# Gated recurrence over the heads: state tiles of 64 tokens in place of blocks of 16, and the next head's projections issued between them

### What is the reference?

```
def _hgrn2(q, log_f, v, s0):            # L = 16, n = T // L blocks
    k = -jnp.expm1(log_f)               # k = 1 - f
    G = jnp.cumsum(log_f, axis=2)       # within a block
    q_dec = q * jnp.exp(G)
    k_inc = k * jnp.exp(-G)
    scores = jnp.where(causal, einsum(q_dec, k_inc), 0.0)   # within a block
    o_intra = einsum(scores, v)
    k_tail = k * jnp.exp(G_last - G)
    def step(S, inp):                   # S is 128 x 128
        o = einsum(qd, S)
        S = decay * S + einsum(kt, v)
        return S, o
```

### What does the change do?

A state now covers four blocks, 64 tokens (`QUAD`), so a head has 9 state steps: 8 for the prompt and 1 for the sample. The decays stay relative to blocks of 16. What the larger tile needs is a factor from one block to another inside the tile, and these factors are in a table `dfac` of 192 columns that DVE fills from the last column of each block's product (`band`). The keys exist in 13 blocks per tile (`kj`: of 4 + 1 + 2 + 3, for the four query blocks each the keys of its own and of earlier blocks, scaled to its start; the untouched blocks are zero), the keys of the increments (`kt`) are scaled to the tile's end, and a second query `ha_q` is scaled from the tile's start.

Scores: 4 matmuls per tile, 36 per head, each with 64 key columns as weights and 16 queries moving, into PSUM rows 0 to 63 or 64 to 127. Increments: one matmul per tile with 64 token rows as contraction. Outputs: one matmul with the state and one with the masked scores per tile. POOL's `vmask` and the ring of states are gone; two instructions mask the scores of a whole head. PE's projections of head h+1 stand behind the transposes, behind the increments, behind the outputs of the prompt and behind the output of the sample. SyncE waits for the states' stores before it loads the residual.

```
-                    for b in range(n // BLK):
-                        v.scalar_tensor_tensor(out=srn[:, (k + 1) % SRING, :],
-                                               in0=s_in[:] if g_ == NBLK_P else srn[:, k % SRING, :],
-                                               scalar=hp[:, BLK * g_ + BLK - 1:BLK * g_ + BLK],
-                                               in1=ps[:, 6 + b // 4, P * (b % 4):P * (b % 4) + P],
-                                               op0=ALU.mult, op1=ALU.add).then_inc(s("state"), 1)
+                dve.wait_ge(s("score"), h + 1)
+                v.tensor_tensor(sc[:, 0:4, :], ps[:, 5, 0:4 * QUAD].rearrange("p (a t) -> p a t", a=4),
+                                causal2[:].rearrange("p (x t) -> p x t", x=1).to_broadcast([P, 4, QUAD]), ALU.mult)
+                v.tensor_tensor(sc[0:QUAD, 4, :], ps[0:QUAD, 5, 4 * QUAD:5 * QUAD], causal2[0:QUAD, :],
+                                ALU.mult).then_inc(s("scm"), 1)
+                for q in range(NQ_P):
+                    next_state(h, q)
+                if h:
+                    head_y_lo(h - 1)
+                split_lo(4 + h)
+                dve.wait_ge(s("st_in"), 16 * (h + 1))
+                next_state(h, NQ_P)
                 if h + 1 < HEADS:
                     decays(h + 1)
                 head_end(h)
...
+                v.tensor_copy(band(0), dec)
                 link(v.reciprocal(f_[:], hp[:]))
+                v.tensor_tensor(kj[:, :, 0:13:4, :], quads(hk[:]), quads(f_[:]), ALU.mult).then_inc(s("hg_dve"), 1)
+                link(v.tensor_tensor(band(1), band(0)[:, 0:3], dec[:, 1:4], ALU.mult))
                 dve.wait_ge(s("z_free"), zbase + 2)
                 v.tensor_tensor(ha[:], q_[:], hp[:], ALU.mult).then_inc(s("hg_dve"), 1)
-                v.tensor_tensor(hb[:], hk[:], f_[:], ALU.mult).then_inc(s("hg_dve"), 1)
-                dve.wait_ge(s("hg_dve"), 4 * h + 3)
-                last = blocks(hp[:])[:, :, BLK - 1:BLK].to_broadcast([P, NBLK, BLK])
-                v.tensor_tensor(blocks(q_[:]), blocks(hb[:]), last, ALU.mult).then_inc(s("hg_dve"), 1)
+                link(v.tensor_tensor(band(2), band(1)[:, 0:2], dec[:, 2:4], ALU.mult))
+                link(v.tensor_tensor(band(3), band(2)[:, 0:1], dec[:, 3:4], ALU.mult))
+                dve.wait_ge(s("hg_dve"), 7 * h + 2)
+                v.tensor_tensor(quads(kt[:]), kj[:, :, 0:13:4, :], over_block(4, 4), ALU.mult).then_inc(s("hg_dve"), 1)
+                for j in range(1, 4):
+                    v.tensor_tensor(kj[:, :, 3 * j:4 * j, :], kj[:, :, 0:4 * j:4, :], over_block(j, j),
+                                    ALU.mult).then_inc(s("hg_dve"), 1)
...
+            g.tensor_tensor(causal2[:], causal[:, 0:QUAD], causal[:, QUAD:P], ALU.add).then_inc(s("pc"), 1)
+            g.memset(kj[:], 0.0).then_inc(s("pc"), 1)
+            g.memset(dfac[:], 1.0).then_inc(s("pc"), 1)
...
+                def scores(q):
+                    r0, c0 = QUAD * (q % 2), QUAD * (q // 2)
+                    for j in range(4):
+                        ins = te.matmul(ps[r0:r0 + QUAD, 5, c0 + BLK * j:c0 + BLK * j + BLK],
+                                        kj[:, q, 3 * j:3 * j + 4, :].rearrange("p b i -> p (b i)"),
+                                        ha[:, QUAD * q + BLK * j:QUAD * q + BLK * j + BLK], start=True, stop=True)
+                    return ins
...
+                def outputs(q):
+                    rows = slice(QUAD * (q % 2), QUAD * (q % 2) + QUAD)
+                    out = ps[:, 4 + q % 2, QUAD * (q // 2):QUAD * (q // 2) + QUAD]
+                    if q:
+                        if q < NQ_P:
+                            pe.wait_ge(s("state"), NQ * h + q)
+                        else:
+                            pe.wait_ge(s("st_in"), 16 * (h + 1))
+                        te.matmul(out, srn[:, q - 1, :] if q < NQ_P else s_in[:],
+                                  ha_q[:, QUAD * q:QUAD * q + QUAD], start=True, stop=False)
+                    return te.matmul(out, vtok[rows, q // 2, :], sc[rows, q // 2, :], start=(q == 0), stop=True)
```

More of the change, by code:

```diff
@@ L104, in stream_kernel @@
         causal = small("causal", P)
-        blkmask = small("blkmask", 8)
         m0 = small("m0", BLK)
@@ L2311, in increments @@
-                def increments(tt, u):
-                    n = HTILES[tt][1]
-                    pe.wait_ge(s("vmask"), 5 * h + tt + 1)
-                    if h or tt:
-                        pe.wait_ge(s("state"), NBLK * h + (8 * (tt - 1) + 4 * (u + 1) if tt else 0))
-                    te.matmul(ps[:, 6 + u, :], ktok[0:n, tt, :], vmask[0:n, 4 * u:4 * u + 4, :].rearrange("p b d -> p (b d)"),
-                              start=True, stop=True).then_inc(s("uinc"), 1)
-                score(0)
@@ L2322, in _ @@
-                increments(0, 0)
-                increments(0, 1)
-                for tt, (t0, n) in enumerate(HTILES):
-                    i = 5 * h + tt
-                    if h + 1 < HEADS and tt < 2:
-                        z_tile(3 + h, tt)
-                    pe.wait_ge(s("scm"), i + 1)
-                    if i:
-                        pe.wait_ge(s("ho"), i)
-                    te.matmul(ps[:, 4, 0:n], vtok[0:n, tt, :], sc[0:n, 0:n], start=True, stop=False)
-                    nb = n // BLK
-                    for b in range(nb):
-                        g_ = t0 // BLK + b
-                        k = g_ + (tt == 4)
-                        if b == 4 and tt < 4:
-                            increments(tt + 1, 0)
-                        if g_ == NBLK_P:
-                            pe.wait_ge(s("st_in"), 16 * (h + 1))
-                        elif g_:
-                            pe.wait_ge(s("state"), NBLK * h + g_)
-                        ins = te.matmul(ps[:, 4, BLK * b:BLK * b + BLK], s_in[:] if g_ == NBLK_P else srn[:, k % SRING, :],
-                                        ha[:, BLK * g_:BLK * g_ + BLK], start=False, stop=(b == nb - 1))
-                    ins.then_inc(s("o_done"), 1)
-                    if tt < 4:
-                        score(tt + 1)
-                        if HTILES[tt + 1][1] == P:
-                            increments(tt + 1, 1)
@@ new lines, in increment @@
+                def increment(q):
+                    rows = slice(QUAD * (q % 2), QUAD * (q % 2) + QUAD)
+                    return te.matmul(ps[:, 6 + q % 2, P * (q // 2 % 4):P * (q // 2 % 4) + P], ktok[rows, q // 2, :],
+                                     vtok[rows, q // 2, :], start=True, stop=True)
+                pe.wait_ge(s("hg_tok"), 4 * h + 4)
+                pe.wait_ge(s("hg_dve"), 7 * h + 7)
+                for q in range(NQ):
+                    ins = scores(q)
+                ins.then_inc(s("score"), 1)
@@ new lines, in _ @@
+                for q in range(NQ_P):
+                    ins = increment(q)
+                ins.then_inc(s("uinc"), 1)
+                if nxt:
+                    z_tile(3 + h, 1)
+                def outputs(q):
+                    rows = slice(QUAD * (q % 2), QUAD * (q % 2) + QUAD)
+                    out = ps[:, 4 + q % 2, QUAD * (q // 2):QUAD * (q // 2) + QUAD]
+                    if q:
+                        if q < NQ_P:
+                            pe.wait_ge(s("state"), NQ * h + q)
+                        else:
+                            pe.wait_ge(s("st_in"), 16 * (h + 1))
+                        te.matmul(out, srn[:, q - 1, :] if q < NQ_P else s_in[:],
+                                  ha_q[:, QUAD * q:QUAD * q + QUAD], start=True, stop=False)
+                    return te.matmul(out, vtok[rows, q // 2, :], sc[rows, q // 2, :], start=(q == 0), stop=True)
@@ new lines, in _ @@
+                pe.wait_ge(s("scm"), h + 1)
+                for q in range(NQ_P):
+                    ins = outputs(q)
+                ins.then_inc(s("o_done"), 1)
+                pe.wait_ge(s("state"), NQ * h + NQ_P - 1)
+                increment(NQ_P).then_inc(s("uinc"), 1)
+                if nxt:
+                    z_tile(3 + h, 2)
+                pe.wait_ge(s("ho"), 2 * h + 1)
+                outputs(NQ_P).then_inc(s("o_done"), 1)
+                if nxt:
+                    z_tile(3 + h, 3)
```

182 lines of the change are left out of this document (87 added, 95 removed).

### What did one profiled run look like?

One profiled execution on the slowest core, in us unless ns is written; L12 is line 12 of the kernel. 1 busy time (PEld: TensorE's weight loads), 2 busy tenths in 40 slices (PEclk: granted clock), 3 DMA queues, 4 the chain that ended last, 5 costly groups with the idle time before them and its releaser, 6 DMA issues.

```text
span 1656.8 us, 17183 instructions
## 1 busy us (share of the span) xinstructions
PE 1252.3 (76%) x6635; PEld 971.0 (59%) x6635; DVE 1057.2 (64%) x1130; ACT 710.8 (43%) x640; POOL 304.6 (18%) x274
## 2 busy tenths in 40 slices
PE   3978899879718999999378443889962899999930
PEld 3877778657615666666256342877852566666620
DVE  3775555644526777888486899442371777777825
ACT  3552122210306676777322441741230667667621
POOL 4002121110042000000330693000006000000036
PEclk9988889859759999999779567899965999999975
DMA  8529110005257999998726107160125899999854
GB/s 211 208 52 47 63 56 1 6 14 175 102 177 240 365 374 359 374 380 309 247 67 121 19 1 57 35 237 11 51 102 184 276 363 359 365 360 378 297 147 116
DMA packets 151592, 302.58 MB, mean 183 GB/s; under 512 B 23656, under 2 KB 45448, under 8 KB 151464
## 3 DMA queue, kind: packets, MB, share of 16 engines
q1 hardware_dynamic: 134736, 246.04, 46.4%
q0 software_dynamic: 16800, 55.78, 11.5%
HBM read 265.80 MB, written 33.64 MB: 181 GB/s over the span
## 4 chain that ended last, share of the span: by engine, by line
PE 33%; DMA 24%; DVE 22%; ACT 10%; issue 5%; POOL 4%; SPq 1%; another core or an unknown queue 1%; POOLq 0%; ACTq 0%; DVEq 0%
DMA raw<-in_moe_w_up 17%; PE ps L2239 8%; PE ps L2240 7%; PE ps L2241 7%; DVE wlo L671 7%; ACT whi L597 6%; PE ps L2318 2%; PE ps L2342 2%; DMA u_d<-ub 2%; PE ps L1708 2%; POOL xg L323 1%; DMA raw<-in_w_in_ab 1%; PE ps L361 1%; DVE s_jtmp L1510 1%; DMA xg<-xtok,slot 1%
## 5 line engine op out<-in xcount | busy, mean ns | idle before, releaser
L671 DVE TENSOR_TENSOR wlo<-raw,whi 128x4096 fp32r<-128x4096 f32 x92 | 407.1, 4425 | 135.7 <-ACT whi L597 135.6
L597 ACT ACTIVATE whi<-raw 128x4096 fp32r<-128x4096 f32 x92 | 333.8, 3628 | 145.7 <-DMA raw<-in_moe_w_down 79.1
L2239 PE MATMUL ps<-whi,xet_lo 128*96 128x512 f32 x512 | 208.6, 407 | 40.2 <-ACT hx L610 36.2
L2240 PE MATMUL ps<-wlo,xet_hi 128*96 128x512 f32 x512 | 204.9, 400 | 0.0
L2241 PE MATMUL ps<-whi,xet_hi 128*96 128x512 f32 x512 | 204.6, 400 | 0.0
L2239 PEld LDWEIGHTS ps<-whi,xet_lo 128*96 128x96 f32 x512 | 84.2, 165 | 85.1 <-issue 52.2
L2239 PE MATMUL ps<-ft_hi,wlo 128*128 128x288 f32 x384 | 121.4, 316 | 15.3 <-DVE wlo L2033 14.6
L2240 PE MATMUL ps<-ft_lo,whi 128*128 128x288 f32 x384 | 116.0, 302 | 0.0
L2241 PE MATMUL ps<-ft_hi,whi 128*128 128x288 f32 x384 | 115.9, 302 | 0.0
L2239 PE MATMUL ps<-whi,ht_lo 128*96 128x512 f32 x256 | 104.9, 410 | 11.9 <-DVE ht_lo L685 8.9
L2241 PEld LDWEIGHTS ps<-whi,xet_hi 128*96 128x96 f32 x512 | 84.2, 164 | 37.4 <-issue 0.3
(11 more groups left out here) (449 smaller groups left out, 2399.1 us busy)
## 6 DMA issues: line engine op xcount, KB each, us to landing
raw<-in_moe_w_gate SPq DMA_DIRECT2D x32, 2048.0 KB, 10.3
raw<-in_moe_w_up SPq DMA_DIRECT2D x32, 2048.0 KB, 10.5
raw<-in_moe_w_down SPq DMA_DIRECT2D x30, 2048.0 KB, 10.4
xe<-xg POOLq DMA_DIRECT2D x32, 384.0 KB, 7.7
yg<-ysb POOLq DMA_DIRECT2D x32, 384.0 KB, 6.0
raw<-in_w_in_ab SPq DMA_DIRECT2D x16, 512.0 KB, 7.7
raw<-in_w_out_s SPq DMA_DIRECT2D x4, 2048.0 KB, 8.9
xg<-zeros POOLq DMA_DIRECT2D x4, 1536.0 KB, 14.7
```

The costliest lines, as they stand in the source:

```text
L597: sa.activation(whi[q][:], raw[q][:], ACT.Copy).then_inc(s(f"hi{q}" + L), 1)
L671: v.tensor_tensor(wlo[q][:], raw[q][:], whi[q][:].bitcast(F32), ALU.subtract).then_inc(s(f"lo{q}" + L), 1)
L2239: te.matmul(out, l_lo, r_hi, start=first, stop=False)
L2240: te.matmul(out, l_hi, r_lo, start=False, stop=False)
```

### How long did it take before?

| | us |
|---|---|
| median of three runs | 1659.16 |
| span of the profiled execution, first to last instruction | 1656.8 |
| PE busy | 1252.3 (76%) |
| DVE busy | 1057.2 (64%) |
| ACT busy | 710.8 (43%) |
| POOL busy | 304.6 (18%) |
| L2188, state steps: DVE busy, idle just before | 48.6, 84.4 |
| stage of the four heads, first transposed key to output projection | 143.91 to 369.93 |

### What did the forecast say?

PE was taken as the bound, handing token tiles to and fro with DVE. Gains of 3.0 (head 0), 20.1 and 32.7 (loops) and 19.1 (head 3) sum to 74.9 us, giving 1584; range 1568 to 1607.

### Did it help?

The edit saved 3.8% of the run time.

| | before | changed |
|---|---|---|
| first comparison: median, us | 1659.43 (4 runs, 1654.98 to 1665.67) | 1594.63 (4 runs, 1592.33 to 1602.71) |
| second comparison (e9) | 1662.84 (11 runs) | 1598.30 (6 runs) |
| profiled span | 1656.8, a second profile 1671.2 | 1594.7, a second profile 1599.6 |
| output projection starts | 369.93, second 381.70 | 316.14, second 316.21 |
| from there to the end | 1286.9, second 1289.5 | 1278.6, second 1283.4 |

The changed kernel is faster: ratio 0.9619, 95% interval 0.9581 to 0.9658; in the second comparison 0.9611 (0.9574 to 0.9648). That is 64.8 and 64.5 us. Forecast were 1584 us and a range of 1568 to 1607. The time lies 10.6 us above the forecast and just outside the narrower range of the main case, 1576 to 1594. The stage, which the forecast was about, missed by more: its end was forecast at 295 and came at 316.1.

What follows compares the result with a forecast made beforehand.

Steps and rivals of the forecast that it cites:

- main case: The forecast of 1584 us itself, with its own range of 1576 to 1594; chance 0.62.
- the loop: Heads 0 to 2: path through DVE's `decays` and most of PE's program, three projections included, 41.7 us a head.
- floor of the range: Scores: lowest price 0.03 us an instruction, 2.3 us a head; ceiling 7.3, taken 3.6.
- rival 1: Narrow matmuls cost what wide ones did, and narrow stretches may lower the clock: 1605, scores alone 1599; chance 0.20.
- allowance of 1.0 for clock and handshakes: Heads 0 to 2: 1.0 us added to the summed 40.65 for handshakes and a stretch at lower clock.
- The outputs: Prompt outputs on PE: 30 instructions at 0.10, 3.0 us, plus 0.5 for changes between 128 and 64 rows: 3.5.
- Head 0: Key transposes start at 140.9 against 143.91, 3.0 us gained; the projection covers ACT's stall; then a 41.7 us loop.
- Rival 3: Head 0: a stall while small stores are under way may catch DVE in `decays`, up to 9 us, 1593; chance 0.10.
- Head 3: Last head, no projections, all in sequence mostly at the lower clock: 29.0 us against 48.1, 19.1 gained.
- a loop over 46 us: Sign that the prediction is wrong: a head's period above 46 us, where 41.7 was forecast.
- The slow one: Second rival: clock stays low on PE, 70.2 us a head, 1670; decided from a loop of 66.7; chance 0.03.
- The fourth: Rival: weight split or states late, so outputs wait, 2 us lost in each of three heads: 1590; no own chance.

Runs made afterwards that it cites:

- e9: The changed kernel run and profiled again, unchanged: 1598.30 us, ratio 0.9611 to the kernel before.
- e2: Changed kernel with all seven state products of the prompt's outputs issued before the eight score products: 1583.15 us (one time).
- e12: e8 with the eight small stores of recurrent states issued behind head 3 instead of ahead of head 0: 1581.44 us, ratio 0.9498 to the kernel before.
- e11: The kernel before, unchanged, profiled a second time: 1672.74 us (one time).
- e8: Changed kernel with e2's grouping, sample output directly behind the prompt's outputs, and sums between third and fourth projection: 1569.73 us, ratio 0.9434 to the kernel before.
- e1: Changed kernel with the prompt's outputs issued two tiles at a time, two state products then two score products: 1582.84 us (one time).
- e5: Changed kernel with its larger tiles, but the next head's projections back at their old places: 1610.58 us, ratio 0.9678 to the kernel before.
- e4: Changed kernel with the eight small stores of recurrent states issued behind head 1 instead of ahead of head 0: 1601.40 us (one time).

### Why was the prediction right, and which terms were off?

**What bounds the kernel, and the loop.** Right. The hand-over of states between PE and DVE is gone, the loop runs through `decays` and three projections, and the wait of the forecast, 2 to 3 us for `kt`, is the wait that came (3.05).

**Terms of a head.** Measured in head 1: transposes 0.5, first projection 8.1 (forecast 6.4), scores 2.65 (3.6), increments 1.1 (1.8), second projection 6.55 (6.4), outputs with the increment of the sample 5.5 (3.8), third projection 8.0 (6.4), sample 0.8 (0.4), `decays` 10.9 (10.9), handshake 0.1: sum 44.2 against 41.7. The narrow score matmuls cost 0.037 us an instruction, near the floor of the range, so the first half of rival 1 fell. Its other half came true in size but only in part in place: it had the clock fall behind the scores and behind the outputs, 2 us a head; it fell behind the outputs and, in this profile, behind the pause, 1.5 us each, and the projection behind the scores was at full clock. The allowance of 1.0 for clock and handshakes was mis-sized; it was 3.1, and in head 2 of the first profile about 6.

**The outputs** are where I had weighed the rule against the trace. The row of a single change had said 0.1 us at most, and the sum had 0.5 for all of them. Alternating products of 64 columns pay 0.19 each (e2), 2.7 a head. The Trainium skill's rule in "TensorEngine Tiling (Array Packing)", Key Properties, that a change of mode drains the engine, agrees with these runs, and even the bound was too low by half. That the clock can fall behind the outputs was in rival 1; that it hangs on the alternation and not on the narrow products was in neither.

**Head 0** was the largest miss: 53.3 and 56.4 us for 41.7. I had put it at the price of the others, and had the stall covered by the projection. The projection did cover ACT's wait, but PE was held at its own issue as well (1.04 and 3.69) and then ran most of its scores, the increments and a projection at the lower clock. Rival 3 named the stores and a price of up to 9, but expected them to catch DVE. e12 gives the size: 9.3 to 13.2 us (36.6 against 45.9 and 49.8).

**Head 3**: 30.6 for 29.0, with its outputs at the lower clock throughout; 27.1 in e2.

**The sum.** The stage gained 53.8 us between the first two profiles, not 74.9. The missing 21.1 are 11.6 in head 0, 2.5 and 5.4 in heads 1 and 2, and 1.6 in head 3. Half of this doesn't show in the median. In the first profile the rest of the program was 8.3 us shorter, without a cause in the stage, and the medians differ by 2.7 us more than the two profiled spans. Besides, the stage of before varies: against e11 the changed kernel's stage gains 65.5, and the rest another 6.1. So the loop was right, but that the time lies 10.6 and not 21 us above 1584 is luck: it comes from a part of the program that the forecast took as fixed.

**The signs.** Of those that the prediction named, the wait for `kt`, scores under 4 us and no wait for a state came. The clock from 150 to 266 was 0.87, not over 0.9, and the outputs took 5.25 for 3.5. And one sign of being wrong came: a loop over 46 us, in head 0 of both profiles (53.3, 56.4) and in head 2 of the first (47.1).

**The rivals.** The slow one (clock low throughout) needed a loop over 66.7; the longest was 56.4, with the clock at 0.92 in head 1. The fourth did not occur: no output waited for a state.

**The better version.** e8 takes both falls of the clock away and beats both kernels, twice. What it leaves is head 0. Moving the stores there gains the stage and loses it again behind; a place where neither the heads nor the residual's load meet them wasn't tried.

### What carries over to other kernels?

Where matmuls of 128 and 64 rows alternate, group them: a change costs 0.19 us, and here the lower clock in the next dense block cost half as much again. Small pauses and small alternations can share one effect on the clock, so remove all of them or expect little; in head 1 one alone gave 0 to 4.3 us, both 9.0. And take two profiles of a kernel whose clock varies before building a sum on one: here the stages of the same program ended 11.8 us apart.

### What did the runs show of the hardware?

- Changes between products of 128 and 64 rows on PE, 64 columns: 0.36 us between products that take 0.23 and 0.12 when grouped, so 0.19 a change; 0.12 in pairs (e1).
- Stores of one word to a channel (eight of 2 KB) went with pauses of ACT of 7.9 to 11.4 us and of PE of up to 8.9 (e5), in head 0 in all profiles but two; the pauses moved with them to head 2 in e4, and behind the heads (e12) none came, but a load of 256 KB behind them took 39.6 us.
- In e4 a POOL sum of 64 columns took 4.42 us, as long as the DVE weight split that started 0.18 before it. In the changed kernel it takes 0.47 (rows below): it starts 0.29 before the end of the same split and ends 0.18 behind it, as in e4. The keys of head 0 came at 140.91 for this reason, not at the 138.8 that I had forecast for e4. The Trainium skill says in "SBUF — State Buffer", section "SBUF: two separate sides", that a VectorE operation with two SBUF inputs and a GpSimd operation that reads SBUF lock the port pair they share for the whole instruction; the rows of both kernels agree.

```profile
123.45 4.42 DVE L2029 TENSOR_TENSOR wlo<-raw,whi 128x4096 fp32r<-128x4096 f32 x1
...
127.58 0.47 POOL L1840 TENSOR_TENSOR causal<-causal 128x64 f32<-128x64 f32 x1
```
